# Three of eight activation blocks scaled and split on GpSimd ahead of the first attention head

**Trace summary.** How to read it: one execution, slowest core, us unless ns; L and a number is a source line. 1 busy time by engine, 2 the same in 40 slices (tenths; PEclk the granted TensorE clock), 3 DMA queues, 4 the chain that set the end, 5 groups by cost and what they waited for, 6 DMA issues and landing times. The chain is left out here.

```text
span 1815.7 us, 33251 instructions
## 1 busy us (share of the span) xinstructions
PE 1625.3 (90%) x10339; PEld 1345.5 (74%) x10339; DVE 805.3 (44%) x1589; ACT 751.1 (41%) x1537; POOL 233.4 (13%) x375
## 2 busy tenths in 40 slices
PE   4599998998998987969899898999989899998798
PEld 3378988988988966958576685867768576685598
DVE  5517627526635635353524435243352524425421
ACT  2424225125224323134546455454555546455411
POOL 0011001001001000002203022130211203130000
PEclk7699988988989978979999999999999999999899
DMA  8623124124123134333213132221212213132143
GB/s 287 211 75 89 55 72 135 47 73 135 42 80 106 40 96 154 107 111 91 72 46 99 36 86 59 69 80 49 87 51 72 79 44 98 36 88 60 46 121 95
DMA packets 129200, 157.96 MB, mean 87 GB/s; under 512 B 13442, under 2 KB 104097, under 8 KB 129130
## 3 DMA queue, kind: packets, MB, share of 16 engines
q0 software_dynamic: 23776, 73.46, 13.7%
q1 hardware_dynamic: 94410, 70.54, 12.7%
q10 hardware_dynamic: 10944, 12.98, 2.1%
HBM read 127.33 MB, written 29.59 MB: 86 GB/s over the span
## 5 line engine op out<-in xcount | busy, mean ns | idle before, releaser
L1429 PE MATMUL at_psP<-at_x_high,at_w_split 128*128 128x512 f32 x1024 | 255.5, 402 | 0.0
L1429 PEld LDWEIGHTS at_psP<-at_x_high,at_w_split 128*128 128x128 f32 x1024 | 190.7, 189 | 43.7
L1400 POOL DMA_DIRECT2D at_vc<-in_cache_v x256 | 138.4, 541 | 281.6 <-issue 281.6
L1132 PE MATMUL op_ps<-op_G_high,op_w_high 128*128 128x352 f32 x384 | 126.9, 330 | 26.5 <-DVE op_G_low L1202 22.9
L1794 DVE SCALAR_TENSOR_TENSOR at_w_split<-w,mod,at_w_split 128x128 fp32r<-128x128 f32 x256 | 70.1, 347 | 178.3 <-ACT at_w_split L1621 178.3
L602 PE MATMUL gl_psP<-Hh,gl_w_high 128*128 128x352 f32 x384 | 132.8, 346 | 1.8 <-ACT gl_low L788 1.4
L1429 PE MATMUL at_psP<-at_x_low,at_w_split 128*128 128x512 f32 x512 | 128.4, 392 | 0.4 <-DVE at_x_low L1817 0.4
L602 PE MATMUL gl_psP<-Hl,gl_w_high 128*128 128x352 f32 x384 | 128.7, 335 | 0.0
L602 PE MATMUL gl_psP<-Hh,gl_w_low 128*128 128x352 f32 x384 | 128.5, 335 | 0.0
L1132 PE MATMUL op_ps<-op_G_low,op_w_high 128*128 128x352 f32 x384 | 125.2, 326 | 0.0
L1132 PE MATMUL op_ps<-op_G_high,op_w_low 128*128 128x352 f32 x384 | 125.0, 325 | 0.0
(11 more groups left out here) (278 smaller groups left out, 3323.0 us busy)
## 6 DMA issues: line engine op xcount, KB each, us to landing
at_kc<-in_cache_k SPq DMA_DIRECT2D x256, 64.0 KB, 2.0
at_vc<-in_cache_v POOLq DMA_DIRECT2D x256, 64.0 KB, 2.2
w<-in_w_in_a POOLq DMA_DIRECT2D x24, 512.0 KB, 7.4
gl_wm<-in_ada_w_b POOLq DMA_DIRECT2D x24, 512.0 KB, 4.6
gl_wm<-in_ada_w_kv POOLq DMA_DIRECT2D x16, 512.0 KB, 7.0
w<-in_w_in_b POOLq DMA_DIRECT2D x16, 512.0 KB, 4.9
su_w<-in_ada_w_a POOLq DMA_DIRECT2D x6, 1024.0 KB, 10.2
su_w<-in_ada_w_a SPq DMA_DIRECT2D x6, 1024.0 KB, 15.2
```

The source lines that it names most:

```text
L1132: mm = nc.tensor.matmul(ps[:, u % 2, 0:THIRD], ws[:, b, k, :], thirds(gs[:, k, :])[j], start=(k == 0 and n == 0), stop=(k == KC - 1 and n ...
L1400: pool.dma_start(vc[:, bass.ds(n, 1), :], A["cache_v"][bass.ds(page, 1), :, bass.ds(i, 1), :].rearrange("n p h d -> p (n h) d")).then_inc( ...
L1429: mm = nc.tensor.matmul(psP[:, unit % 2, :], (wh, wl, wh)[n][name][:, k, :], halves((Xh, Xh, Xl)[n][:, k, :])[j], start=(r == 0), stop=(r ...
```

**Starting point.**

| | before |
|---|---|
| median of three runs | 1814.93 us (1811.6 to 1820.94) |
| the profiled execution, its own time | 1817.31 us |
| its span, first to last instruction | 1815.7 us |
| TensorE matmuls busy | 1625.3 us (90%) |
| VectorE busy | 805.3 us (44%) |
| ScalarE busy | 751.1 us (41%) |
| GpSimd busy | 233.4 us (13%) |
| mean granted TensorE clock | 0.925 |

**Computes.**

```python
def rms_norm(x, g):
    x32 = x.astype(jnp.float32)
    y = x32 * lax.rsqrt(jnp.mean(x32 * x32, axis=-1, keepdims=True) + EPS)
    return (y * g.astype(jnp.float32)).astype(x.dtype)

def ada_mod(x, c, g, w_ada, b_ada, n):
    mod = jax.nn.silu(c) @ w_ada + b_ada
    parts = [p[:, None, :] for p in jnp.split(mod, n, axis=-1)]
    h = rms_norm(x, g) * (1.0 + parts[1]) + parts[0]
    return h, parts[2:]
...
def diff_block(x, c, attend, lam, lam_init, norm_g, ada_w, ada_b, w_in, g_q, g_sub, w_out):
    h, (gate,) = ada_mod(x, c, norm_g, ada_w, ada_b, 3)
    b_, t_, _ = h.shape
    q, z = jnp.split(h @ w_in, [QB], axis=-1)
    q = rms_norm(q.reshape(b_, t_, H_B, 2, DQK_B), g_q)
    o = attend(q, lam)
```

**Patch.** GpSimd takes the scaling of blocks 5, 6 and 7 and their low parts; VectorE keeps blocks 0 to 4. VectorE waits for the three scaled blocks before the sample columns, and then raises the counter that ScalarE watches; after its own five low parts it waits for GpSimd's and raises TensorE's counter. In `setup` one semaphore is merged into another.

```diff
-    def dve_rstd(self, eng):
+    def dve_rstd(self, eng, ks=range(KC)):
         eng.wait_ge(self.rs_ready, self.use + 1)
-        for k in range(KC):
+        for k in ks:
             self.nc.vector.tensor_tensor(self.src[:, k, :], self.src[:, k, :], self.rs[:], ALU.mult).then_inc(self.xr_ready, 1)
...
-                nc.vector.tensor_tensor(K["nlam"][:], lame[:, 1:2], lame[:, 0:1], ALU.subtract).then_inc(s_lam2, 1)
-                dve.wait_ge(s_lam2, 1)
+                nc.vector.tensor_tensor(K["nlam"][:], lame[:, 1:2], lame[:, 0:1], ALU.subtract).then_inc(s_lsum, 1)
+                dve.wait_ge(s_lsum, 3)
...
+        POOL_FROM = 5
...
+        s_pool = sem("pool_blocks")
...
                 pool.sem_inc(s_proj, UNITS)
+                pool.wait_ge(norm.rs_ready, norm.use + 1)
+                for k in range(POOL_FROM, KC):
+                    nc.gpsimd.tensor_tensor(x[:, k, :], x[:, k, :], norm.rs[:], ALU.mult).then_inc(s_pool, 1)
+                for k in range(POOL_FROM, KC):
+                    pool.wait_ge(s_hi, x_no(k))
+                    nc.gpsimd.tensor_tensor(Xl[:, k, :], x[:, k, 0:TP], Xh[:, k, :], ALU.subtract).then_inc(s_pool, 1)
                 pool.wait_ge(s_pt, 16)
...
                 dve.wait_ge(K["sem"]("scales_ready"), 3)
-                norm.dve_rstd(dve)
+                norm.dve_rstd(dve, range(POOL_FROM))
+                dve.wait_ge(s_pool, KC - POOL_FROM)
+                dve.wait_ge(norm.xr_ready, KC + POOL_FROM)
+                dve.sem_inc(norm.xr_ready, KC - POOL_FROM)
                 samples()
                 low("q", 0, first=True)
-                for k in range(KC):
+                for k in range(POOL_FROM):
                     dve.wait_ge(s_hi, x_no(k))
                     V.tensor_tensor(Xl[:, k, :], x[:, k, 0:TP], Xh[:, k, :], ALU.subtract).then_inc(s_lo, 1)
+                dve.wait_ge(s_pool, 2 * (KC - POOL_FROM))
+                dve.wait_ge(s_lo, x_no(POOL_FROM - 1))
+                dve.sem_inc(s_lo, KC - POOL_FROM)
                 low("k", 0)
```

More of the change, by code:

```diff
@@ L226, in setup @@
         s_sel = sem("modsel_ready")
-        s_lsum, s_lps, s_lexp, s_lam2 = sem("lam_sums"), sem("lam_bcast"), sem("lam_exp"), sem("lam_diff")
+        s_lsum, s_lps, s_lexp = sem("lam_steps"), sem("lam_bcast"), sem("lam_exp")
         s_xps, s_xev, s_mev, s_scl = sem("x_turned"), sem("x_copied"), sem("mod_ready"), K["sem"]("scales_ready")
```

**Effect.** The kernel needs nearly the same time, 0.37% more.

The changed kernel took 1822.84 us (median of 13 runs) against 1814.93 us before; that median and its spread, which the table above calls a median of three, are of 13 runs too. The ratio is 1.0037, with a 95% interval of 1.0027 to 1.0047: 0.4% slower, some 5 to 8.5 us.

The account below looks back on a forecast made before the run. VectorE was taken to bound the attention stage's start, with TensorE waiting. Turns (scalings 11.9 us, then 15.5 us) lose 5 us, 1820 us; side by side gains about 2 us, 1813 us; at 6 in 10 for turns, 1819 us, range 1810 to 1825.

Parts of the forecast that it names:

- TensorE waits for VectorE at the start of the attention stage: Start of the attention stage: TensorE idles 13.91 us until the sample columns and 0.41 us before the eighth low part.
- a shift there reaches the end whole: From 821 us TensorE is fed without a gap, so a shift of the first query projection's end reaches the kernel's end.
- the engines take turns: Scalings and low parts: VectorE and GpSimd alternate at reading, a loss of 5 us, 1820 us; chance 6 in 10.
- the time without turns (1813): Same stage, both engines side by side: samples about 2 us earlier, the kernel gains about 2 us, 1813 us.
- The estimate of 2.0 us for one GpSimd operation: GpSimd's two-input operations: 2.0 us each, chosen between a floor of 1.25 us and 3.2 us from the memset rate.
- The scalings were forecast at 11.9 us: Eight scalings under turns: 5 x 1.18 + 3 x 2.0 = 11.9 us instead of 9.44.
- The sum of 15.5 us for samples, query split and low parts: After the scalings, under turns: 1.65 + 2.1 + 5.7 + 6.0 us; last low part ends at 825.5 instead of 820.5 us.
- The way to a clear loss: Turns with GpSimd at 3.2 us an operation: scalings 15.5 us, the rest 19.1 us, TensorE 12 us late, 1827 us.

**Why the prediction was right, and where its sum was off.**

The words used here: VectorE and GpSimd share eight scalings (a block of 128x1056 times the reciprocal root) and eight low parts (a block less its rounded high part). Between these two rounds VectorE makes the sample columns, which TensorE projects first, and the query split, eight small operations that make the low part of the query weights. TensorE then takes sixteen products with the high parts, eight with the low parts, and a second group of sixteen with the high parts.

The main cause of the loss is that VectorE and GpSimd take turns when VectorE's operation has two operands in SBUF and GpSimd's reads SBUF. Each of GpSimd's six operations held VectorE up for 2.1 to 2.2 us: the five scalings took 12.59 us where 5.9 us were due (3 x 2.2 more), and the query split took 8.47 us where 2.18 us were due (3 x 2.1 more). That is 13.0 us lost for 7.0 us of work given away (3 x 1.18 us of scalings, 3 x 1.14 us of low parts). With GpSimd's operations replaced by memsets, every wait and handoff kept, VectorE was back at 5.93 and 2.18 us and the kernel at 1811.19 us beside 1816.62 us before; with only the reciprocal root moved to PSUM for VectorE's scalings, they took 5.91 us beside GpSimd's unchanged ones, and the kernel 1819.27 us. So neither the handoffs nor GpSimd's being slow makes the loss. Nor is it that both read the same root, since the query split shares no operand with GpSimd's low parts. The changed kernel took 1.0037 of the time before (1.0027 to 1.0047).

Point by point:

- That TensorE waits for VectorE at the start of the attention stage, and that a shift there reaches the end whole: right as far as the runs can tell. TensorE's second group of high products came 8.0 us later by the clock of the trace (7.56 us counted from the first scaling), and the medians differ by 7.9 us (5 to 8.5 by the ratio's interval). The span of the profiled execution grew by 5.5 us only: the time from these products to its end was between 992 and 996 us in the six profiles, and did not follow the shift. So "whole" is shown to some 2 or 3 us and no closer.
- That the engines take turns, at 6 in 10: right in mechanism, and shown by the memset kernel and the PSUM kernel just told of. When it was forecast it was a judgement: no row then showed both engines reading, and the range of 1810 to 1825 us held the time without turns (1813) as well as that with turns (1820), so that the time fell into it speaks for neither. The Trainium skill, "SBUF — State Buffer", section "Who interferes with whom", says that a VectorE instruction with two SBUF inputs contends with a GpSimd instruction that reads SBUF, not with one that only writes it. The trace agrees on both halves: 12.59 us beside reads, 5.93 us beside writes.
- The estimate of 2.0 us for one GpSimd operation: close, but low. Undisturbed it takes 2.4 us (2429 ns, with VectorE reading the root from PSUM). What it costs VectorE is a little less, 2.1 to 2.2 us. The scalings were forecast at 11.9 us and took 12.59. The Trainium skill, "GPSIMD Engine Reference", section "3.1 Elementwise — side-by-side cycle accounting", has 4497 ns for an add of 2048 fp32 columns; scaled to 1056 columns that is an estimate of 2.3 us, near the 2.4 us of the trace.
- The sum of 15.5 us for samples, query split and low parts, by which the last low part ends at 825.5 instead of 820.5 us and the loss is 5 us: this is the step that was mis-sized. The total was nearly right: the last low part ended at 827.05 us. But it was not what TensorE waited for. GpSimd's three low parts fell on the query split, which stands ahead of TensorE's high products, and not on VectorE's low parts behind it. TensorE therefore idled 4.76 us for the split, and sixteen high products (5.77 us) and eight low ones still had to follow. The loss was 3.25 us at the samples, plus 4.76 us at the split, less 0.45 us where the old waits fell away: 7.56 us, not 5.
- The way to a clear loss, 1827 us with 3.2 us an operation: it did not come to that. GpSimd's 3.42 us for a scaling in the changed kernel are 2.4 us of its own, and the rest is waiting for its turn.

Each half of the change costs by itself: with the scalings alone on GpSimd the kernel took 1.0022 (1.0006 to 1.0039) of the time before, with the low parts alone 1.0054 (1.0036 to 1.0071). Their losses up to TensorE's second group of high products, 3.25 and 6.26 us, add to more than the 7.56 us of both. With the low parts alone GpSimd holds up the sample columns, and TensorE has nothing to do meanwhile; with both, GpSimd holds up the query split, in part beside TensorE's 3.62 us of sample products.

**What to carry to other kernels.**

Before giving part of VectorE's elementwise work to GpSimd, ask whether both will read SBUF at the same time: here three operations moved saved VectorE 3.5 us and held it up 6.7 us. Each GpSimd operation of 2.4 us cost VectorE 2.0 to 2.2 us, whether it met a scaling of 1.25 us, the query split's operations of 0.35 us or a copy of 0.17 us, so look at what VectorE runs meanwhile and who waits for that, not only at what was moved. Shorter GpSimd operations were not tried. If work must stay on both, one of VectorE's operands can be put into PSUM: with the root there the same split of the scalings ran side by side. It took another copy by ScalarE, which put VectorE off by 1.1 us, and with the low parts still on GpSimd the kernel was about level with the one before (1.0012, 1.0000 to 1.0024).

**What was not expected of the hardware.**

- A VectorE copy with a single SBUF operand of eight columns (171 ns undisturbed) took 2.21 and 2.31 us beside GpSimd's subtractions in the kernel with the low parts alone on GpSimd. So two SBUF operands are not the only case. The Trainium skill, "SBUF — State Buffer", section "Who interferes with whom", counts copies among the operations that can contend, under conditions on their operands; no run here tells which property of the copy does it.
- The alternation is regular. In the scalings both engines ran one operation each with a period of 3.39 us, and GpSimd paid as well: 3.42 instead of 2.43 us an operation. Against the short operations of the query split GpSimd's subtractions stayed at 2.38 to 2.47 us, and VectorE bore nearly all of it.
- ScalarE's copies of the same blocks kept their 1.04 to 1.06 us beside both engines.
